# State and tap rows issued behind the channel rows, their product moved to GpSimd, and three small steps of the one-core decoder kernel moved to later places

## The chip, the cores and the metric

The kernel runs on one core of a Trainium2 chip. The metric is the device time of one execution in microseconds (us). Engines are named as in the profile: PE is TensorE, PEld its weight loads, DVE is VectorE, ACT is ScalarE, POOL is GpSimd, SP is SyncE, which issues most transfers. A name with q (SPq, POOLq) is the queue of that engine.

## The reference, cut to what matters

One layer of a hybrid decoder for 512 prompt tokens and 8 sample tokens (520 columns in all), all in fp32:

```python
xn = rmsnorm(x, norm1_g)
q, k, v, glu, gates = split(xn @ w_in)                  # w_in (1024, 8704)
u = glu_a * sigmoid(glu_b)                              # 1024 channels
c = causal_dwconv([state_conv | u], conv_w) + conv_b    # width 31
c = silu(layernorm(c)) @ w_conv_out
a = combine(dilated attention of 3 head groups; the sample queries read the caches) @ w_attn_out
h = x + (sigmoid(g_A) * a + sigmoid(g_C) * c) @ w_o
y = h + relu(rmsnorm(h) @ w_ff1)**2 @ w_ff2
```

For the eight sample tokens the convolution is a product of 30 stored rows (state_conv) with 30 rows of taps, summed over the rows. Their attention scores are products of one query with the stored keys, summed over 64 elements ("dots" below), then a softmax over 323 keys for each of 64 pairs of token and head ("sample softmax").

## The kernel before, in words

**Units.** Every product with a weight matrix is cut into units of 128 output channels. A unit's weights (512 KB) are loaded by SP into one of two buffers `w_raw`, rounded by ACT into `w_high` (`cast`, L1047), and the rest `w_low` is made by DVE (`split`, L1349). PE then does three products of 8 k-tiles and two column halves, 48 matmuls of 260 columns (L702). SP loads unit n+2 once `split` of unit n is done; ACT casts unit n+2 once PE has finished unit n. The GLU part has 16 units, then come four blocks of 11 units for q, k, v and gate channels (each `qkv_pair`, `act_pair`, `dve_pair`), 8 units `U_CGATE`, 8 `U_COUT`, and the rest.

**The start.** SP issues the prompt rows, the gain, the weights of units 0 and 1, then the channel rows: `chan_rows`, 31 rows of taps in one transfer (L483) and four vectors (L485). Then come the weights of unit 2, behind `split` of unit 0. POOL builds constants and then issues sixteen transfers, eight of `state_rows` and eight of `tap_rows` (L1669, L1670), 120 KB each in pieces of 256 bytes. PE transposes x and does units 0 and 1 in column halves: unit 0 half 0, unit 1 half 0, then the transposes of the channel rows (L738, wait on `chan_in`), unit 0 half 1, unit 1 half 1. ACT copies the transposed rows into `chan` (L1088). Behind that copy ACT's next work is the cast of unit 2, and DVE has seven small operations on constants (L1409 to L1420) ahead of its split of unit 2.

**Sample convolution.** DVE multiplies `state_rows` by `tap_rows` in step 9 of the 16 GLU steps (L1449), and sums the rows in step 11 (L1452). PE and later DVE use the sum. POOL goes on to its later work behind `sconv` 6, the end of that.

**Dots.** In each of the last three of the four blocks DVE does, at steps 0, 1, 2, the product of keys and queries, the sum of it, and both for the third group (L1266, L1270). They stand behind the square split (`sq_low`, L1306) and ahead of `norm(i - 1)` (L1289 to L1297). PE starts the projection of step 3 when `norm(0)` is done, that of step 4 when `norm(1)` is done.

**Sample softmax.** In the `U_CGATE` loop PE transposes the scores behind unit 2 (L806, which waits for `centred`, all eight subtractions of the mean, L1471). Behind unit 3 it sums the squares (L798, waits for `csq_sum`, L1479). DVE takes the minimum in step 3 (L1482), ACT the exponential at the end of its step 3 (L1131), DVE the reciprocal and the scaling at the end of its step 4 (L1517, L1519), and PE transposes the probabilities behind unit 6 (L814, waits for `s_pn`). On ACT, step 4 goes on with SiLU and rounding of three channel tiles (`ln_silu`), each later step with three or two more. On DVE, steps 5 to 7 begin, behind their split, with `c_part` of these tiles (L1246), which needs ACT's rounding.

All orders are written out by hand, engine by engine. The diff touches the GLU start and the `U_CGATE` loop on PE and ACT, `dve_pair` and both of DVE's loops, and POOL's start.

Of the kernel before, what the change touches and what calls it, by code (L numbers as in the profile page):

```python
# [49 lines left out]
ALU = mybir.AluOpType  # L50
# [8 lines left out]
TS = 8  # L59
# [25 lines left out]
U_GLU = 0  # L85
# [29 lines left out]
def build_step(nc, x_prompt, x_sample, cache_k1, cache_v1, cache_k2, cache_v2, cache_k3, cache_v3,  # L115
# [13 lines left out]
    with ctx:  # L129
# [170 lines left out]
        def pair(n):  # L300

            return ps[:, 2 * n:2 * n + 2, 0:HT]
# [381 lines left out]
        def _(pe):  # L684
# [48 lines left out]
            x_transposes(3)  # L733
            x_transposes(4)
            unit(U_GLU + 1, 0, 0, pair(1), x_high, x_low, hs=(0,))
            pe.wait_ge(chan_in, 16 * 5)
            for k in range(KT):
                mm = pe.transpose(ps[:, 5, k * NCV:(k + 1) * NCV], chan_rows[:, k * P:(k + 1) * P], ident[0:NCV, 0:NCV])  # L738
            mm.then_inc(chan_tr, 1)
            pe.wait_ge(x_low_done, 5)  # L740
            unit(U_GLU, 0, 0, pair(0), x_high, x_low, hs=(1,)).then_inc(unit_done, 1)
            unit(U_GLU + 1, 0, 0, pair(1), x_high, x_low, hs=(1,)).then_inc(unit_done, 1)
            pe.wait_ge(chan_done, 1)
            unit(U_GLU + 2, 0, 0, pair(2), x_high, x_low).then_inc(unit_done, 1)
# [32 lines left out]
            for j in range(8):  # L777
                if j == 1:
                    pe.wait_ge(o_norm, 2 + 8)
                unit(U_CGATE + j, 0, 0, tile(j, 0, 0), x_high, x_low).then_inc(unit_done, 1)  # L780
                if j == 0:
                    pe.wait_ge(gate_copied, 2 + 8)
                    pe.wait_ge(c_summed, 1 + KT)
                    for h in range(2):
                        for odd in range(2):
                            mm = pe.matmul(ps[:, 4 + h, 0:HT], ones[:, :], c_sum[:, odd, h * HT:(h + 1) * HT], start=odd == 0, stop=odd == 1)
                    mm.then_inc(mean_done, 1)
                if j == 1:
                    pe.wait_ge(tb_free, 2 + 4 * TB_PER_T)
                    for k in range(KT):  # L790
                        mm = pe.transpose(ps[0:CW - 1 + TS, 6 + k // 4, (k % 4) * P:(k % 4 + 1) * P],
                                          u_in[:, k, TP:UW], ident[:, :])
                    mm.then_inc(ut_done, 1)
                if j == 3:
                    pe.wait_ge(csq_sum, KT - 1)
                    pe.wait_ge(ut_copied, 1)
                    for h in range(2):
                        mm = pe.matmul(ps[:, 6 + h, 0:HT], ones[:, :], ln_sq[:, 0, h * HT:(h + 1) * HT], start=True, stop=True)  # L798
                    mm.then_inc(var_done, 1)
                if j == 2:  # L800
                    pe.wait_ge(s_red, 2 * NB)
                    pe.wait_ge(centred, KT)
                    at = 0
                    for g in range(G):
                        n = SROWS[g]
                        mm = pe.transpose(ps[0:64, 4, at:at + n], s_score[0:n, g, :], ident[0:n, 0:n])  # L806
                        at += n
                    mm.then_inc(s_tr, 1)
                if j == 6:
                    pe.wait_ge(s_pn, 1)  # L810
                    at = 0
                    for g in range(G):
                        n = SROWS[g]
                        mm = pe.transpose(ps[0:n, 5, g * 64:(g + 1) * 64], s_prob[:, at:at + n], ident[0:64, 0:64])  # L814
                        at += n
                    mm.then_inc(s_ptr, 1)
# [225 lines left out]
        def _(act):  # L1042
# [69 lines left out]
            for j in range(8):  # L1112
                cast(U_CGATE + j + 2, 0, 0)
                done(U_CGATE + j, 0, 0)
                if j == 1:
                    act.wait_ge(s_red, 2 * NB)
                if j == 6:
                    act.wait_ge(gates_stored, 64)
                act.activation(halves(gate_c[:, j, :]), pair(j % 2), ACT.Copy).then_inc(tile_free, 1)
                if j == 1:  # L1120
                    act.wait_ge(ut_done, 1)
                    act.activation(state_out[:, :].rearrange("r (h c) -> r h c", h=2), ps[0:CW - 1 + TS, 6:8, :], ACT.Copy).then_inc(ut_copied, 1)
                if j == 3:
                    act.wait_ge(var_done, 1)
                    act.activation(halves(ln_rstd[:, :]), ps[:, 6:8, 0:HT], ACT.Ln, bias=eps_col[:, :]).then_inc(ln_sd, 1)
                    act.wait_ge(ln_sd, 1)
                    act.activation(ln_rstd[:, :], ln_rstd[:, :], ACT.Exp, scale=-0.5).then_inc(ln_rs, 1)
                    act.wait_ge(row_step, 3)
                    act.activation(row_mix[:, 0:2, :], row_mix[:, 0:2, :], ACT.Exp).then_inc(row_exp, 1)
                    act.wait_ge(s_mx, 1)  # L1130
                    act.activation(s_prob[:, :], ps[0:64, 4, 0:SKEYS], ACT.Exp, scale=-1.0, bias=s_small[0:64, 4:5],  # L1131
                                   accum_out=s_small[0:64, 6:7]).then_inc(s_exp, 1)
                if j in (4, 5, 6):
                    if j == 6:
                        act.wait_ge(row_w_done, 1)
                    for k in range(3 * (j - 4), min(3 * (j - 3), KT)):
                        ln_silu(act, k)
                if j in (0, 1):
                    for k in range(4 * j, 4 * (j + 1)):
                        ln_square(k)  # L1140
# [107 lines left out]
        def dve_pair(dve, split, tt, t2, glu_taps):  # L1248
# [51 lines left out]
            for i in range(8):  # L1300
                split(U_QKV + PER_T * t2 + i + 2, 2 * PER_T, tt)
                if i < 6:
                    dve.wait_ge(sq_done, cnt(6, i + 1))
                    dve.tensor_copy(sq_high[:, i % 2, :], square[:, i % 2, :]).then_inc(sq_high_done, 1)
                    dve.wait_ge(sq_high_done, cnt(6, i + 1))
                    dve.tensor_tensor(sq_low[:, i % 2, :], square[:, i % 2, :], sq_high[:, i % 2, :].bitcast(F32),  # L1306
                                      ALU.subtract).then_inc(sq_split, 1)
                    if i == 0 and t == 0:
                        glu_taps(KT)
                    if t and i < 3:  # L1310
                        dots(t - 1, i)
                if 1 <= i <= 6:
                    norm(i - 1)
                taps(i)
            taps(8)

# [28 lines left out]
        def _(dve):  # L1345
# [92 lines left out]
            for u in range(16):  # L1438
                split(U_GLU + u + 2, 0, 0)
                n = u // 2  # L1440
                if u % 2:
                    dve.wait_ge(glu_sig_done, n + 1)
                    dve.tensor_tensor(halves(u_in[:, n, CW - 1:UW]), pair(u % 4 - 1), halves(glu_sig[:, n % 2, :]), ALU.mult).then_inc(u_done, 1)
                    dve.wait_ge(u_done, n + 1 + 2)
                    glu_taps(n)
                if u == 9:
                    dve.wait_ge(state_in, 16 * TS)
                    dve.wait_ge(tap_rows_in, 16 * TS)
                    dve.tensor_tensor(state_rows[:, :, :], state_rows[:, :, :], tap_rows[:, :, :], ALU.mult).then_inc(sconv, 1)  # L1449
                if u == 11:  # L1450
                    dve.wait_ge(sconv, 1)
                    dve.tensor_reduce(state_sum[:, :], state_rows[:, :, :].rearrange("p r e -> p e r"), AX.X, ALU.add).then_inc(sconv, 1)  # L1452
# [13 lines left out]
            for j in range(8):  # L1466
# [5 lines left out]
                if j in (1, 2):  # L1472
                    for n in range(4 * j - 4, 4 * j if j == 1 else 4 * j - 1):
# [3 lines left out]
                        if made:  # L1477
                            dve.wait_ge(csq_sum, made)
                        dve.tensor_tensor(ln_sq[:, a, :], ln_sq[:, a, :], ln_sq[:, b, :], ALU.add).then_inc(csq_sum, 1)  # L1479
                if j == 3:  # L1480
                    dve.wait_ge(s_tr, 1)
                    dve.tensor_reduce(s_small[0:64, 4:5], ps[0:64, 4, 0:SKEYS], AX.X, ALU.min).then_inc(s_mx, 1)  # L1482
                    dve.wait_ge(ln_rs, 1)
                if j in (3, 4):
                    for k in range(4 * (j - 3), 4 * (j - 2)):
# [15 lines left out]
                if j == 4:  # L1501
# [10 lines left out]
                        for y in range(2):  # L1512
                            w = dve.scalar_tensor_tensor(row_w[:, y, b, :], row_mix[:, y, :], quarter[:, b:b + 1], total, ALU.mult, ALU.mult)
                    w.then_inc(row_w_done, 1)
                if j == 4:
                    dve.wait_ge(s_exp, 1)
                    dve.reciprocal(s_small[0:64, 7:8], s_small[0:64, 6:7]).then_inc(s_rs, 1)  # L1517
                    dve.wait_ge(s_rs, 1)
# [107 lines left out]
        def _(pool):  # L1626
# [29 lines left out]
            for half in range(2):  # L1656
                hp = slice(half * E, (half + 1) * E)
                for g in range(G):
# [6 lines left out]
                                    pattern=[[-NB, HEADS], [0, E]], channel_multiplier=1))  # L1665
            pool.affine_select(out=by_head_sel, in_=by_head_sel, compare_op=ALU.is_ge, fill=0.0, base=NB - 1,
                               pattern=[[NB, HEADS], [0, E]], channel_multiplier=-1).then_inc(sel_done, 1)
            for b in range(TS):
                pool.dma_start(state_rows[b * 16:(b + 1) * 16, :, :], state_conv[0, b].rearrange("r (q e) -> q r e", e=E)).then_inc(state_in, 16)  # L1669
                pool.dma_start(tap_rows[b * 16:(b + 1) * 16, :, :], conv_w[0, 0:CW - 1].rearrange("r (q e) -> q r e", e=E)).then_inc(tap_rows_in, 16)  # L1670

            def cache_tile(src, g):

# [166 lines left out]
```

## Time and profile before

| what | value |
|---|---|
| median of 3 runs | 1025.25 us (1023.96 to 1025.38) |
| the profiled execution | 1024.54 us |
| its span in the trace | 1022.8 us |
| PE busy | 996.0 us (97%) |
| DVE busy | 606.1 us (59%) |
| ACT busy | 418.3 us (41%) |
| POOL busy | 150.4 us (15%) |
| mean granted TensorE clock | 0.994 of full speed |

Busy is the time in which an engine executes; what is left of the span it waits. Times inside the trace are counted from the start of the span. The profiled execution took 1.7 us more than its span, and 0.7 us less than the median.

### The profile page before, as it was taken

What the parts mean: (1) busy time and instruction counts of PE and PEld (TensorE: products, weight loads), DVE (VectorE), ACT (ScalarE), POOL (GpSimd) and SP (SyncE); (2) the same over time, 40 slices, a digit from 0 to 9 for tenths busy, and PEclk for the clock granted to TensorE, in tenths of its full rate; (3) what the DMA queues carried; (4) which work ended last, traced back from release to release, by engine and by line L of the source; (5) the groups of instructions that cost most, each with busy time, mean ns of one, the idle gap of its engine ahead of it and who ended that gap; (6) DMA issues with size and microseconds to landing.
All of it is one profiled execution on the core that took longest, in us unless ns stands there. A gap on an engine that the chain in (4) does not pass through costs nothing.

```text
span 1022.8 us, 21085 instructions
## 1 busy us (share of the span) xinstructions
PE 996.0 (97%) x8342; PEld 973.0 (95%) x8342; DVE 606.1 (59%) x905; ACT 418.3 (41%) x698; POOL 150.4 (15%) x227
## 2 busy tenths in 40 slices
PE   7599999999999999999999999999999999999998
PEld 7599999999999999989989999999999999999998
DVE  5367878988879878898845545644422234442221
ACT  5122234644644563465733544445421134542221
POOL 8000010330241042036210222200000000000110
PEclk9799999999999999999999999999999999999999
DMA  9722587689489489755755233544443434434442
GB/s 204 105 86 82 152 288 250 205 220 325 134 219 341 152 218 317 204 133 160 209 169 181 78 90 110 165 133 146 127 151 123 152 126 137 140 128 150 145 144 72
DMA packets 174127, 170.53 MB, mean 167 GB/s; under 512 B 8660, under 2 KB 163620, under 8 KB 171349
## 3 DMA queue, kind: packets, MB, share of 16 engines
q1 hardware_dynamic: 163016, 137.50, 42.6%
q0 software_dynamic: 11040, 32.05, 12.9%
q8 instruction: 48, 0.79, 0.3%
q14 instruction: 23, 0.19, 0.1%
HBM read 160.17 MB, written 64.86 MB: 220 GB/s over the span
## 4 chain that ended last, share of the span: by engine, by line
PE 84%; DVE 8%; DMA 4%; ACT 2%; issue 1%; SPq 0%; ACTq 0%; DVEq 0%
PE ps L702 76%; DMA w_raw<-in_w_in_dram 4%; DVE w_low L1349 2%; DVE conv L1242 2%; PE ps L642 2%; PE ps L629 1%; DVE k L1266 1%; ACT w_high L1047 1%; PE ps L616 1%; PE ps L598 1%; DVE s_score L1270 1%; PE ps L591 1%; PE ps L620 1%; DMA x_tok<-in_x_prompt_dram 1%; PE ps L831 1%
## 5 line engine op out<-in xcount | busy, mean ns | idle before, releaser
L1349 DVE TENSOR_TENSOR w_low<-w_raw,w_high 128x1024 fp32r<-128x1024 f32 x152 | 193.8, 1275 | 320.7 <-ACT w_high L1047 320.5
L1047 ACT ACTIVATE w_high<-w_raw 128x1024 fp32r<-128x1024 f32 x152 | 160.8, 1058 | 451.4 <-PE ps L702 410.3
L702 PE MATMUL ps<-x_high,w_high 128*128 128x260 f32 x1600 | 331.9, 287 | 6.0 <-DVE qk L1289 2.8
L702 PE MATMUL ps<-x_high,w_low 128*128 128x260 f32 x1600 | 325.7, 283 | 0.0
L702 PE MATMUL ps<-x_low,w_high 128*128 128x260 f32 x1600 | 325.2, 283 | 0.0
L702 PEld LDWEIGHTS ps<-x_high,w_high 128*128 128x128 f32 x1600 | 248.5, 189 | 11.5 <-issue 3.7
L702 PEld LDWEIGHTS ps<-x_high,w_low 128*128 128x128 f32 x1600 | 248.5, 189 | 0.0
L702 PEld LDWEIGHTS ps<-x_low,w_high 128*128 128x128 f32 x1600 | 248.2, 189 | 0.0
L1242 DVE SCALAR_TENSOR_TENSOR conv<-u_in,chan,conv 128x512 f32<-128x512 f32 x240 | 163.5, 746 | 0.2
L702 PE MATMUL ps<-hid_high,w_high 128*128 128x260 f32 x512 | 103.6, 284 | 0.0
L702 PE MATMUL ps<-hid_high,w_low 128*128 128x260 f32 x512 | 103.1, 283 | 0.0
L702 PE MATMUL ps<-hid_low,w_high 128*128 128x260 f32 x512 | 102.9, 283 | 0.0
L702 PEld LDWEIGHTS ps<-hid_high,w_high 128*128 128x128 f32 x512 | 78.8, 188 | 0.2
L702 PEld LDWEIGHTS ps<-hid_high,w_low 128*128 128x128 f32 x512 | 78.9, 188 | 0.0
L702 PEld LDWEIGHTS ps<-hid_low,w_high 128*128 128x128 f32 x512 | 78.8, 188 | 0.0
L1803 POOL DMA_DIRECT2D out_dram<-y_tok x6 | 4.8, 792 | 350.0 <-ACT ys_tok L1214 350.0
L702 PE MATMUL ps<-c_high,w_high 128*128 128x260 f32 x256 | 51.9, 284 | 0.0
L702 PE MATMUL ps<-c_low,w_high 128*128 128x260 f32 x256 | 51.6, 283 | 0.0
L702 PE MATMUL ps<-c_high,w_low 128*128 128x260 f32 x256 | 51.4, 282 | 0.0
L702 PEld LDWEIGHTS ps<-c_high,w_high 128*128 128x128 f32 x256 | 39.4, 188 | 1.1 <-issue 1.1
L1598 DVE TENSOR_TENSOR hid_low<-hid,hid_high 128x520 f32 (+1 forms) x32 | 22.4, 701 | 29.2 <-ACT hid_high L1202 29.2
L702 PEld LDWEIGHTS ps<-c_low,w_high 128*128 128x128 f32 x256 | 39.4, 188 | 0.0
(246 smaller groups left out, 1059.1 us busy)
## 6 DMA issues: line engine op xcount, KB each, us to landing
w_raw<-in_w_in_dram SPq DMA_DIRECT2D x68, 512.0 KB, 4.8
w_raw<-in_w_ff_dram SPq DMA_DIRECT2D x64, 512.0 KB, 4.0
out_dram<-in_cache_v_dram SPq DMA_DIRECT2D x64, 256.0 KB, 6.1
out_dram<-in_cache_k_dram SPq DMA_DIRECT2D x64, 256.0 KB, 4.0
out_dram<-in_cache_k_dram SPq DMA_DIRECT2D x8, 1022.0 KB, 7.3
out_dram<-in_cache_v_dram SPq DMA_DIRECT2D x8, 1022.0 KB, 11.0
k<-in_cache_k_dram POOLq DMA_DIRECT2D x8, 512.0 KB, 9.8
q<-new_qkv POOLq DMA_DIRECT2D x8, 512.0 KB, 8.7
```

The lines of the kernel that those rows point to most:

```text
L591: mm = pe.matmul(ps[:, nb, 0:HT], head_ones_r[:, :], part[:, i % 2, h * HT:(h + 1) * HT], start=part is sq_high, stop=part is sq_low)
L598: mm = pe.transpose(ps[:, nb, blk * P:(blk + 1) * P], src[:, blk * P:(blk + 1) * P], ident[:, :])
L616: mm = pe.matmul(ps[:, hh, 2 * P - n:2 * P], qk[hp, 0, here], qk[hp, 3, k0:k0 + n], start=True, stop=True)
L620: mm = pe.matmul(ps[:, hh, (g + 1) * P:(g + 2) * P], qk[hp, g, here], qk[hp, 3 + g, here], start=True, stop=True)
L629: mm = pe.transpose(ps[:, nb, n * P:(n + 1) * P], probs[:, hh, n * P:(n + 1) * P], ident[:, :])
L642: mm = pe.matmul(ps[hp, nb, here], v_tok[:, kb, g, hp], probs_t[:, hh, n * P:(n + 1) * P], start=first, stop=last)
L702: mm = pe.matmul(out[:, h, :], w[:, k, n0:n0 + P], x[:, k0 + k, h * HT:(h + 1) * HT], start=(first and k == 0 and n == 0), stop=(last and ...
L831: mm = pe.matmul(ps[32 * b:32 * (b + 1), 4 + half, :], s_prob_t[0:n, g, 4 * half + b, :], v_tiles[g][0:n, 4 * half + b, :], start=g == 0, ...
L1047: act.activation(w_high[a % 2][:, :, :], w_raw[a % 2][:, :, :], ACT.Copy).then_inc(cast_done, 1)
L1242: dve.scalar_tensor_tensor(dst, src, w, dst, ALU.mult, ALU.add).then_inc(tap_done, 1)
L1349: dve.tensor_tensor(w_low[a % 2][:, :, :], w_raw[a % 2][:, :, :], w_high[a % 2][:, :, :].bitcast(F32), ALU.subtract).then_inc(split_done, 1)
L1598: dve.tensor_tensor(hid_low[:, n, :].rearrange("p o c -> p (o c)"), hid[:, j % 2, :], hid_high[:, n, :].bitcast(F32).rearrange("p o c -> p ...
```

## The change

Four edits. PE transposes the channel rows one half unit later. POOL waits for the channel rows before it issues the state and tap rows, and multiplies them itself once they have landed; DVE's product is gone. In `dve_pair` the dots stand behind the norm, with the same conditions. The sample softmax moves one step: PE's transposes of the scores behind unit 3 (and behind the sum of squares, which stands ahead of them in the code), DVE's minimum to step 4 behind the split and ahead of the scaling, ACT's exponential to step 4 ahead of `ln_silu`, DVE's reciprocal and scaling to step 5, where they stand behind `c_part`.

```diff
             unit(U_GLU + 1, 0, 0, pair(1), x_high, x_low, hs=(0,))
+            pe.wait_ge(x_low_done, 5)
+            unit(U_GLU, 0, 0, pair(0), x_high, x_low, hs=(1,)).then_inc(unit_done, 1)
             pe.wait_ge(chan_in, 16 * 5)
             for k in range(KT):
                 mm = pe.transpose(ps[:, 5, k * NCV:(k + 1) * NCV], chan_rows[:, k * P:(k + 1) * P], ident[0:NCV, 0:NCV])
             mm.then_inc(chan_tr, 1)
-            pe.wait_ge(x_low_done, 5)
-            unit(U_GLU, 0, 0, pair(0), x_high, x_low, hs=(1,)).then_inc(unit_done, 1)
...
-                if j == 2:
+                if j == 3:
                     pe.wait_ge(s_red, 2 * NB)
...
                     act.activation(row_mix[:, 0:2, :], row_mix[:, 0:2, :], ACT.Exp).then_inc(row_exp, 1)
+                if j == 4:
                     act.wait_ge(s_mx, 1)
...
-                    if t and i < 3:
-                        dots(t - 1, i)
                 if 1 <= i <= 6:
                     norm(i - 1)
+                if t and i < 3:
+                    dots(t - 1, i)
                 taps(i)
...
-                if u == 9:
-                    dve.wait_ge(state_in, 16 * TS)
-                    dve.wait_ge(tap_rows_in, 16 * TS)
-                    dve.tensor_tensor(state_rows[:, :, :], state_rows[:, :, :], tap_rows[:, :, :], ALU.mult).then_inc(sconv, 1)
...
-                if j == 3:
+                if j == 4:
                     dve.wait_ge(s_tr, 1)
                     dve.tensor_reduce(s_small[0:64, 4:5], ps[0:64, 4, 0:SKEYS], AX.X, ALU.min).then_inc(s_mx, 1)
+                if j == 3:
                     dve.wait_ge(ln_rs, 1)
...
-                if j == 4:
+                if j == 5:
                     dve.wait_ge(s_exp, 1)
                     dve.reciprocal(s_small[0:64, 7:8], s_small[0:64, 6:7]).then_inc(s_rs, 1)
...
+            pool.wait_ge(chan_in, 16 * 5)
             for b in range(TS):
                 pool.dma_start(state_rows[b * 16:(b + 1) * 16, :, :], ...).then_inc(state_in, 16)
                 pool.dma_start(tap_rows[b * 16:(b + 1) * 16, :, :], ...).then_inc(tap_rows_in, 16)
+
+            pool.wait_ge(state_in, 16 * TS)
+            pool.wait_ge(tap_rows_in, 16 * TS)
+            pool.tensor_tensor(state_rows[:, :, :], state_rows[:, :, :], tap_rows[:, :, :], ALU.mult).then_inc(sconv, 1)
```

## Rows read from the trace of the kernel before

**Rows 1.** Who waited for whom, TensorE: total us, times, longest us.

```profile
PE ps L702 <- DVE qk L1289: 2.8, 3, 1.0
```

**Rows 2.** The chain that ended last, its start: start us, us, what.

```profile
16.31 27.04 DMA w_raw<-in_w_in_dram
...
44.63 1.24 DVE w_low L1349
46.00 57.90 PE ps L702 x480
```

**Rows 3.** Timeline of TensorE: start, us, what, idle before and releaser.

```profile
35.54 1.07 PE L738 MATMUL ps<-ident,chan_rows 35*128 35x35 f32 x8 [9.51 <-DMA chan_rows<-in_norm_g_dram]
```

**Rows 4.** Windows: stretch, its length, busy us by engine, PEclk, DMA share, GB/s.

```profile
30.00:35.00 5.00, 0.00 (x0) 0.00 (x0) 0.00 (x0) 0.00 (x0) 0.00 (x0) 0.61 1.09 104
35.00:41.00 6.00, 5.46 (x28) 5.39 (x29) 1.82 (x7) 0.41 (x1) 0.00 (x0) 0.50 0.84 113
```

**Rows 5.** DMA queues between 26 and 34 us: packets, MB, share of 16 engines.

```profile
q0 software_dynamic: 294, 0.75, 101.7%
q1 hardware_dynamic: 12, 0.03, 2.8%
```

**Rows 6.** DMA queues between 36 and 40 us.

```profile
q1 hardware_dynamic: 969, 0.49, 83.3%
```

**Rows 7.** Instructions by tile, state_rows: POOL's issues, duration min/median/max ns, first and last start.

```profile
L1669 POOL DMA_DIRECT2D state_rows<-in_state_conv_dram x8: 622/627/673, 12.6 to 21.3; - x8
```

**Rows 8.** By tile, the first four loads of w_raw: issues, then issue to landing.

```profile
L470 SPq DMA_DIRECT2D w_raw<-in_w_in_dram x4: 390/1542/3907, 3.7 to 20.5; - x4
...
DMA to landing us min/median/max: 9.3/18.0/27.0
```

**Rows 9.** Timeline of VectorE behind the channel copy.

```profile
37.09 0.23 DVE L1409 CAST head_ones_r<-head_ones 128x128 fp32r<-128x128 f32 x1 [12.99 <-ACT chan L1088]
...
38.85 0.19 DVE L1420 TENSOR_REDUCE quarter<-ident 32x4 f32<-32x32 f32 x1
```

**Rows 10.** Timeline: VectorE's splits at two places, GpSimd beside the second.

```profile
65.85 1.22 DVE L1349 TENSOR_TENSOR w_low<-w_raw,w_high 128x1024 fp32r<-128x1024 f32 x1
...
217.70 3.67 DVE L1349 TENSOR_TENSOR w_low<-w_raw,w_high 128x1024 fp32r<-128x1024 f32 x1 [3.79 <-ACT w_high L1047]
...
217.71 2.56 POOL L1712 TENSOR_TENSOR c_sum<-c_sum,conv 128x520 f32<-128x520 f32 x2
```

**Rows 11.** Timeline around step 1 of the second block: the dots' sum, then TensorE.

```profile
227.44 2.28 DVE L1270 TENSOR_REDUCE s_score<-k 128x32 f32<-128x2048 f32 x1
...
230.44 0.39 PE L702 MATMUL ps<-x_high,w_high 128*128 128x260 f32 x1 [0.95 <-DVE qk L1289]
```

**Rows 12.** Timeline of TensorE, VectorE and ScalarE in the U_CGATE loop.

```profile
483.19 0.44 PE L806 MATMUL ps<-ident,s_score 128*64 128x128 f32 x3 [0.84 <-DVE conv L1471]
...
507.47 0.39 PE L814 MATMUL ps<-ident,s_prob 64*128 64x64 f32 x3
...
486.66 2.16 DVE L1479 TENSOR_TENSOR ln_sq<-ln_sq 128x520 f32<-128x520 f32 x3
...
492.17 0.48 DVE L1482 TENSOR_REDUCE s_small<-ps 64x1 f32<-64x323 f32 x1
...
497.19 1.23 DVE L1349 TENSOR_TENSOR w_low<-w_raw,w_high 128x1024 fp32r<-128x1024 f32 x1 [0.60 <-ACT w_high L1047]
...
504.98 0.38 DVE L1519 TENSOR_SCALAR s_prob<-s_prob,s_small 64x323 f32<-64x323 f32 x1
...
506.42 1.91 DVE L1246 TENSOR_TENSOR c_low<-conv,c_high 128x520 fp32r<-128x520 f32 x3
...
494.24 0.51 ACT L1131 ACTIVATE s_prob<-ps,s_small 64x323 f32<-64x323 f32 x1
...
497.67 1.28 ACT L941 ACT_TABLE_LOAD   x1
...
503.13 1.04 ACT L1047 ACTIVATE w_high<-w_raw 128x1024 fp32r<-128x1024 f32 x1
```

## The prediction

> **What bounds the kernel now.** I read the page first: PE is busy for 97% of the span, so only what makes PE wait or run slowly is worth anything. Then who waited for whom on TensorE, the chain of waits, and the timelines around each place that the diff touches; last the DMA queues at the start, since the diff moves sixteen transfers there.
>
> The largest wait of the whole kernel is at the start: PE stands still for 9.51 us until the channel rows have landed at about 35.5 us [rows 3], from 26.0 us on. In that pause the granted clock falls: 0.61 on average from 30 to 35 us, and 0.50 (the 1.2 GHz level) from 35 to 41 us, while PE does the transposes and the two half units [rows 4]. Then PE waits again: unit 2's weights were issued at 16.31 and took 27.04 us to land, so that it starts only at 46.00 [rows 2]. From there PE runs through, ten units in 57.90 us, 5.79 each. So 20.0 us pass between 26.0 and 46.00 for work that lasts about 5.8 (two half units) and 0.8 (transposes, an estimate at full clock from the 1.07 of rows 3).
>
> Why are both transfers late? Between 26 and 34 us queue q0, POOL's, fills the DMA engines (101.7%) with 294 packets, while q1, SP's, gets 12 packets through [rows 5]. q0 carries the state and tap rows, sixteen issues of about 0.63 us from 12.6 us on [rows 7]. As soon as the channel rows are in, q1 moves 969 packets in four microseconds [rows 6]: that is a weight load which had been waiting. The last two of the first four loads were issued by 20.5 us [rows 8].
>
> Two small waits are in reach of the diff too: three times about 0.95 us for `norm(0)` [rows 1, 11], and 0.84 us at the score transposes [rows 12].
>
> **Edit 1, the start (a gain of 12.4 us).** The channel rows are issued long before POOL's flood now begins, and nothing but x and two weight loads is ahead of them. In the stretch of rows 5 a packet of theirs went by every 8/12 = 0.67 us; at 2.8% of sixteen engines for 8 us, 3.6 us for 12 packets, one takes 0.30 us itself. For 31 rows the 0.67 make 20.7 us (what we see), the 0.30 make 9.3. From about 14 us that is a landing between 20 and 24 us. PE now has unit 0 half 1 to do first, from 26.0 to 28.9, so it finds them there. Then transposes to 29.7, unit 1 half 1 to 32.6. ScalarE's copy and VectorE's constants follow the transposes: before, VectorE began at 37.09, 1.55 after PE began the transposes, and was done at 39.04 [rows 3, 9], 1.95 later. Now it begins at about 30.25 (1.35 after 28.9 at full clock), is free at 32.2, splits unit 2 in 1.24 and PE starts 0.13 behind [rows 2]: 33.6 instead of 46.00, with a new wait of 1.0 us for that split. This needs unit 2's weights by 30.2, when ScalarE is free to cast them: issued at 16.31, they have the queue to themselves until the flood's first packets at about 22 to 25 us. Unit 3's weights, issued at 20.5, are needed by 36.9 (39.4, when unit 3 starts, less cast, split and gaps, 2.5).
>
> The Trainium skill ("DMA: Bandwidth & Descriptors", section "Why a DMA increments its semaphore by 16 and not by 1") says that a transfer uses the largest number of engines up to 16 that divides its slowest dimension; 31 rows would all go to one engine. The trace agrees in kind: one packet in 0.67 us is what one engine alone would do.
>
> **What the flood hits instead (a loss of 0.4).** It starts with the landing of the channel rows, eight to ten microseconds later than before, takes 16 x 0.63 = 10 us to issue and about 20 us of all engines, so it ends at 44 to 48 us. Beside it stand the weights of units 4 and 5, issued at about 33.5 and 35. Unit 4's are due at 42.6 (45.1 less 2.5). Rows 6 say that q1 gets a load through in 4 us against the tail of the flood, rows 8 that it can take 27.0. Without the channel rows ahead of them I take the nearer, rows 6, and 0.4 us for chance. The bounds are 0 and a wait of PE until the flood is over: landing 48, start 50.5, 5.4 us late.
>
> **Edit 2, the product on POOL (a loss of 1.5).** VectorE loses a 128x1920 product in step 9, but that step had slack: unit 12 follows unit 11 without a wait inside the ten units of 57.90 us [rows 2]. So nothing is gained. On POOL, 128x520 takes 2.56/2 = 1.28 us [rows 10], so 1920 elements take 4.3 to 4.7 us. The rows show that it isn't free for VectorE: a split beside two such sums took 3.67 us instead of 1.22 [rows 10], 2.45 lost in 2.56. The product falls at 45 to 52 us, when VectorE does split, GLU product and eight taps for unit 5's step. Before, the split behind such a stretch ended at 67.07 [rows 10], and PE needed it at 46.00 + 4 x 5.76 = 69.0: slack 2.0. If VectorE loses all of 4.5 us, PE waits 2.5; if the product falls into VectorE's idle time, 0. I take 1.5, nearer to full overlap.
>
> The Trainium skill ("SBUF — State Buffer", "Who interferes with whom") says that a VectorE instruction with two SBUF inputs and a GpSimd one that reads SBUF share a port that one of them holds for its whole length. The trace agrees: 3.67 is 1.22 plus nearly the whole 2.56.
>
> **Edit 3, dots behind the norm (a gain of 2.8).** In step 1 the sum of 2.28 us stood ahead of `norm(0)`, and PE waited 0.95 for it [rows 11]. Now the norm is done 2.2 us earlier, and PE goes straight on; three blocks, 2.8 in all [rows 1]. Behind it the step 2 dots move behind `norm(1)`, which only helps unit 4; the split of step 3 comes some 0.1 us later than ScalarE's cast allows, covered by a whole unit. POOL's next key load is issued 0.5 to 1.5 us later and is needed some 70 us on. Bounds: 2.8 and 2.0 (if something else holds PE for 0.3 each).
>
> **Edit 4, the sample softmax (a loss of 2.4).** Front end: PE no longer waits 0.84 at 483.19, so unit 3 would start at 482.35 and end at 488.1. But the sum of squares needs VectorE's adds, done at 486.66 + 2.16 = 488.82 [rows 12], which hang on VectorE and ScalarE alone. PE waits 0.7 there, and has the score transposes still to do: unit 4 starts where it started. Gain 0, at best 0.3.
>
> Back end: ScalarE reached the table load for SiLU at 497.67. Now the exponential stands ahead of it, and waits for VectorE's minimum, which stands behind the split of 497.19: 498.34 + 0.48 = 498.82 [rows 12]. Exponential and its accumulator take 0.7, so the table load starts at 499.6, 1.9 late. ScalarE has no gap from there to the cast of 503.13, which becomes 505.1; with 1.04 the cast ends at 506.15, the split at 507.4 (1.22). Behind it come three `c_part`, 1.91 [rows 12], to 509.3, then reciprocal and scaling, 0.52, to 509.8. PE wants `s_pn` at 507.47 [rows 12], where before it was done at 504.98 + 0.38 = 505.36. So PE waits 2.4 us, and what follows (unit 7, the next cast, which waits for unit 7) moves with it. Bounds: 0 if the order on ScalarE bites less, 3.0.
>
> **The sum** against the profiled execution: 1024.54 - 12.4 + 0.4 + 1.5 - 2.8 + 2.4 = 1013.6. The median is 0.7 above that execution: 1014.3, said as 1014.
>
> **The rivals.**
> A, the above: 1011 to 1017. Chance 0.58.
> B, a weight load is still caught. One of units 3 to 5 takes 18 to 27 us as the slower half of rows 8. Unit 3, issued at 20.5, would land at 38.5 to 47.5 and start at 41 to 50 instead of 51.8 as before, with up to 2.9 us lost to the half clock behind a long pause (rows 4: 5.7 us at half speed). For unit 4 the 5.4 above, with the clock up to 8. That makes 1017 to 1023, middle 1020. For it: 12 packets against 294 in rows 5. Against it: those 12 are packets of 4 KB of the channel rows, and rows 6. Chance 0.18.
> The skill's first page named above, section "Queues, rings and completion order", has each engine alternate between queues packet by packet; with that, a weight load beside the flood is slow, which is B.
> C, the softmax chain or POOL's product costs PE nothing: 1010 to 1012, middle 1011. For it: my times of edit 4 rest on 2 us of order on ScalarE. Chance 0.11.
> D, slower: the channel rows are slow by themselves and land near 35 us still. Then the flood starts at 35 and ends at about 60, unit 4's weights (issued at 40) land there, and unit 4 starts at 62 to 67 where it started at 57.6: 5 to 9 late, plus 2.9 for the clock, plus 1.5, with -0.4 of edits 3 and 4. 1032 to 1038. It decides if they land after about 30 us. Against it: the 0.30 of a packet. Chance 0.07.
> E, no change: the start's transfers land as before, in sum within 2 us of 1025: 0.06.
>
> **Chances.** 0.2% of this time is 2.05 us, about what a measurement of this kernel can tell from no change. Faster by more: A, C and most of B, 0.86. Within: 0.06. Slower: 0.08. The range has A, C and most of B: 1010 to 1021.5.
>
> **What would show it.** The wait at L738 gone and PE's clock at 1.00 through 26 to 46 us; unit 2 starting near 33.6 behind VectorE's split; q0 full from about 23 to 46; casts of units 4 and 5 not waiting for a transfer; POOL's product near 4.5 us, a tap or split beside it lengthened; no wait on `qk` L1289; a wait of about 0.7 at the sum of squares, and of about 2.4 at the transposes of `s_prob`, with the SiLU table load at +1.9. Wrong it would be if a cast of units 3 to 5 waits for its load, or if the channel rows land after 29 us.

## The result, and the profile after

The changed kernel takes 1021.84 us, the median of 20 runs (1020.17 to 1026.93), against 1025.14 of the kernel before beside it. The ratio is 0.9971, 95% interval 0.9964 to 0.9978: 3.3 us faster, where 11 were forecast. The measured time lies just above the predicted range of 1010 to 1021.5. The profiled execution took 1022.29 us, 2.25 less than that of before.

First the waits of TensorE on others, in the changed kernel (us in all, times, longest). A wait on DVE L1350 is one on a split; the wait for the channel rows is gone, and one of 6.8 us for a split has come.

```profile
PE ps L702 <- DVE w_low L1350: 8.5, 3, 6.8
PE ps L814 <- DVE s_prob L1517: 2.1, 1, 2.1
PE ps L798 <- DVE ln_sq L1476: 0.7, 1, 0.7
PE ps L702 <- DVE qk L1298: 0.7, 2, 0.4
```

Then TensorE's timeline at the start. It answers to [rows 2, 3]: the transposes find their rows there, unit 2 starts at 33.51 instead of 46.00, and unit 4 at 52.05, behind a wait, where two units of 5.79 from 46.00 gave 57.58 before.

```profile
28.79 0.68 PE L740 MATMUL ps<-ident,chan_rows 35*128 35x35 f32 x8
...
33.51 0.48 PE L702 MATMUL ps<-x_high,w_high 128*128 128x260 f32 x2 [0.97 <-DVE w_low L1350]
...
52.05 0.80 PE L702 MATMUL ps<-x_high,w_high 128*128 128x260 f32 x2 [6.79 <-DVE w_low L1350]
```

The chain that ended last says what unit 4 waited for: its weights were issued at 33.56 and landed 15.16 us later. Cast and split follow, and then eight units in 48.97 us, where ten took 57.90 before.

```profile
33.56 15.16 DMA w_raw<-in_w_in_dram
...
48.82 1.06 ACT w_high L1047
49.91 2.10 DVE w_low L1350
...
52.05 48.97 PE ps L702 x384
```

The DMA queues in four stretches: 22 to 24, 24 to 34, 34 to 44 and 44 to 49 us. They answer to [rows 5, 6]. In the second q1 has no row: no load is issued in it until 33.56.

```profile
q1 hardware_dynamic: 932, 0.47, 78.6%
q0 software_dynamic: 39, 0.13, 33.1%
...
q0 software_dynamic: 364, 0.93, 106.5%
...
q0 software_dynamic: 356, 0.90, 103.6%
q1 hardware_dynamic: 28, 0.01, 2.1%
...
q1 hardware_dynamic: 1992, 1.01, 105.5%
q0 software_dynamic: 9, 0.00, 1.4%
```

Three states differ here. Up to 24 us q1 gets unit 3's weights through, while the first state and tap rows set in. From 34 to 44 the sixteen transfers, all issued by 31.35, have the engines: 356 packets of q0 go by and 28 of q1, although unit 4's load has stood in q1 since 33.56. When q0 is empty, both waiting loads go through in five microseconds. In the kernel before, the 969 packets of q1 [rows 6] went by in a stretch in which q0 had only 36, that is behind its flood and not beside it. The other row of that view, from the kernel before, says so:

```profile
q0 software_dynamic: 36, 0.06, 15.2%
```

TensorE's windows (the columns are those of [rows 4]) show what the pause costs beyond itself.

```profile
41.00:46.00 5.00, 4.26 (x36) 4.05 (x34) 0.00 (x0) 0.00 (x0) 0.00 (x0) 1.00 1.07 97
46.00:52.00 6.00, 0.00 (x0) 0.00 (x0) 2.09 (x2) 2.61 (x3) 4.23 (x1) 0.63 0.56 139
52.00:58.00 6.00, 5.95 (x28) 5.95 (x29) 5.96 (x9) 0.00 (x0) 0.00 (x0) 0.51 0.60 175
```

Behind the pause the six microseconds to 58 run at a granted clock of 0.51, the 1.2 GHz level. Eight units at 5.79 would be 46.3; they took 48.97, so the clock cost 2.6.

Product, split and POOL's wait, from the timelines of GpSimd and VectorE:

```profile
21.35 0.67 POOL L1668 DMA_DIRECT2D state_rows<-in_state_conv_dram  x1 [8.66 <-DMA chan_rows<-in_norm_g_dram]
...
46.68 4.23 POOL L1673 TENSOR_TENSOR state_rows<-state_rows,tap_rows 128x1920 f32<-128x1920 f32 x1 [15.32 <-DMA tap_rows<-in_conv_w_dram]
...
49.91 3.22 DVE L1350 TENSOR_TENSOR w_low<-w_raw,w_high 128x1024 fp32r<-128x1024 f32 x2 [11.47 <-ACT w_high L1047]
```

The `x2` row holds two splits; the chain above has the first at 2.10 instead of 1.23. The product stood beside it, and unit 4 lost 0.9 of its 6.8 to that.

Last the sample softmax, TensorE's, ScalarE's and VectorE's timelines, to be held against [rows 12]:

```profile
484.40 1.14 PE L798 MATMUL ps<-ln_sq,ones 128*128 128x260 f32 x4 [0.75 <-DVE ln_sq L1476]
...
505.23 0.40 PE L814 MATMUL ps<-ident,s_prob 64*128 64x64 f32 x3 [2.09 <-DVE s_prob L1517]
...
494.45 0.53 ACT L1132 ACTIVATE s_prob<-ps,s_small 64x323 f32<-64x323 f32 x1 [1.20 <-DVE s_small L1479]
...
495.09 1.28 ACT L941 ACT_TABLE_LOAD   x1
...
500.56 1.04 ACT L1047 ACTIVATE w_high<-w_raw 128x1024 fp32r<-128x1024 f32 x1
...
501.63 1.23 DVE L1350 TENSOR_TENSOR w_low<-w_raw,w_high 128x1024 fp32r<-128x1024 f32 x1 [0.76 <-ACT w_high L1047]
502.78 0.69 DVE L1247 TENSOR_TENSOR c_low<-conv,c_high 128x520 fp32r<-128x520 f32 x1
...
504.79 0.38 DVE L1517 TENSOR_SCALAR s_prob<-s_prob,s_small 64x323 f32<-64x323 f32 x1
```

Counted on TensorE, the changed kernel is ahead of the other by 12.5 us at unit 2, 5.5 at unit 4, and 2.9 at the end of the ten units (101.02 and 103.90). At the score transposes it is 4.5 ahead: unit 3 ended at 483.65 (484.40 less its wait), where the prediction has 488.1 for the kernel before. At the transposes of the probabilities it is 2.2 ahead (505.23 and 507.47), and 2.3 at the end of the span (1020.5 and 1022.8).

### The profile page after: what moved, and what is told of

It is laid out like the page before. It is cut to its first block, busy times and chain, and to the rows that moved or that the text cites. A ratio compares the mean times of both kernels' runs of the same rounds, so it can differ in the third digit from the quotient of the medians.

```text
span 1020.5 us, 21085 instructions
## 1 busy us (share of the span) xinstructions
PE 996.2 (98%) x8342; PEld 973.0 (95%) x8342; DVE 604.6 (59%) x904; ACT 418.5 (41%) x698; POOL 155.4 (15%) x228
## 4 chain that ended last, share of the span: by engine, by line
PE 78%; DVE 9%; DMA 6%; ACT 4%; issue 2%; SPq 0%; ACTq 0%; DVEq 0%
PE ps L702 71%; DMA w_raw<-in_w_in_dram 6%; DVE w_low L1350 3%; DVE conv L1243 2%; ACT w_high L1047 2%; PE ps L642 2%; PE ps L629 1%; PE ps L616 1%; PE ps L591 1%; PE ps L620 1%; DMA x_tok<-in_x_prompt_dram 1%; PE ps L598 1%; PE ps L831 1%; DVE xn_tok L1375 1%; DVE k L1267 0%
## 5 line engine op out<-in xcount | busy, mean ns | idle before, releaser
L1350 DVE TENSOR_TENSOR w_low<-w_raw,w_high 128x1024 fp32r<-128x1024 f32 x152 | 194.5, 1281 | 326.9 <-ACT w_high L1047 326.8
## 6 DMA issues: line engine op xcount, KB each, us to landing
out_dram<-in_cache_k_dram SPq DMA_DIRECT2D x8, 1022.0 KB, 6.9
out_dram<-in_cache_v_dram SPq DMA_DIRECT2D x8, 1022.0 KB, 11.1
```

The costliest lines, as they stand in the source:

```text
L1350: dve.tensor_tensor(w_low[a % 2][:, :, :], w_raw[a % 2][:, :, :], w_high[a % 2][:, :, :].bitcast(F32), ALU.subtract).then_inc(split_done, 1)
```

## The experiments

Each was timed in five rounds beside the kernel before; ratios carry their 95% interval.

**The parts.** The start alone (edits 1 and 2; VectorE's product is left out, which the cut diff does not show):

```diff
+            pe.wait_ge(x_low_done, 5)
+            unit(U_GLU, 0, 0, pair(0), x_high, x_low, hs=(1,)).then_inc(unit_done, 1)
             pe.wait_ge(chan_in, 16 * 5)
...
+            pool.wait_ge(chan_in, 16 * 5)
             for b in range(TS):
...
+            pool.tensor_tensor(state_rows[:, :, :], state_rows[:, :, :], tap_rows[:, :, :], ALU.mult).then_inc(sconv, 1)
```

> The kernel before with edits 1 and 2 alone (POOL waits for the channel rows, PE's transposes one half unit later, product on POOL). Theory (the flood of state and tap rows catches unit 4's load): PE waits some 6.8 us ahead of unit 4 and runs at half clock behind it, 2.9 us are left of the 12.4, so 1022.2 us or a ratio of 0.997. Rival (the start gives its 12.4 and the rest is lost further on): 1013, ratio 0.988.

1020.67 us, ratio 0.9961 (0.9949 to 0.9973). Its trace has unit 4's wait again, 6.5 us. So the start with all its consequences is worth 4.4 us, not the 10.5 of the forecast (12.4 less 0.4 and 1.5), and most of what went missing is already missing here.

The same with the product left on VectorE in step 9 (edit 1 alone, `dve.tensor_tensor` kept, `pool.tensor_tensor` left out):

```diff
+            pool.wait_ge(chan_in, 16 * 5)
             for b in range(TS):
```

> The kernel before with edit 1 alone: POOL waits for the channel rows, PE's transposes one half unit later, the product stays on VectorE. Against start_only (1020.7), which has the product on POOL. Theory: the product on POOL held VectorE's split of unit 4 for 0.9 us and nothing else, so this is 0.9 us faster, 1019.8. Rival (the product on VectorE costs PE time in step 9, now that PE comes earlier): 1021 or more.

1019.72 us, 0.9951 (0.9938 to 0.9965). The medians differ by 0.9, but the intervals overlap, and the two traces show less than that. The longest wait on a split is 5.2 us instead of 6.5. Load and split of unit 4, from the chains of the kernel with the product on GpSimd and of the one with it on VectorE:

```profile
33.57 15.33 DMA w_raw<-in_w_in_dram
...
50.09 1.62 DVE w_low L1349
...
33.63 14.45 DMA w_raw<-in_w_in_dram
...
49.27 1.24 DVE w_low L1349
```

The split is 0.4 shorter, and the load landed 0.8 sooner. The 0.4 is the product's; the 0.8 is not explained.

The dots alone:

```diff
-                    if t and i < 3:
-                        dots(t - 1, i)
                 if 1 <= i <= 6:
                     norm(i - 1)
+                if t and i < 3:
+                    dots(t - 1, i)
```

> The kernel before with the dots behind the norm and nothing else. Theory: the three waits of 0.95 us go, two waits of 0.4 us come, in blocks 3 and 4; 2.0 to 2.8 us faster, ratio 0.9975. Rival (the dots' delay is given back by later loads): ratio 0.999 to 1.000.

1023.05 us, 0.9982 (0.9973 to 0.999): 2 us. The three waits of [rows 1] are gone from its trace. TensorE's row below, from its waits, shows what came instead, at the last operation of `norm`.

```profile
PE ps L702 <- DVE qk L1297: 1.1, 3, 0.4
```

Three waits of 0.4 take back 1.1 of the 2.8. In the changed kernel there are two; TensorE's, VectorE's and ScalarE's timelines of the first say where it is from, a cast that waited for its load and pushed split and norm back:

```profile
334.97 0.51 PE L702 MATMUL ps<-x_high,w_high 128*128 128x260 f32 x2 [0.37 <-DVE qk L1298]
...
331.51 1.23 DVE L1350 TENSOR_TENSOR w_low<-w_raw,w_high 128x1024 fp32r<-128x1024 f32 x1 [3.98 <-ACT w_high L1047]
...
330.41 1.06 ACT L1047 ACTIVATE w_high<-w_raw 128x1024 fp32r<-128x1024 f32 x1 [6.13 <-DMA w_raw<-in_w_in_dram]
```

The softmax alone:

```diff
-                if j == 2:
+                if j == 3:
                     pe.wait_ge(s_red, 2 * NB)
...
+                if j == 4:
                     act.wait_ge(s_mx, 1)
...
-                if j == 4:
+                if j == 5:
                     dve.wait_ge(s_exp, 1)
```

> The kernel before with the sample softmax one step later and nothing else. Theory: PE waits 0.75 us at the sum of squares instead of 0.84 at the score transposes, and 2.1 us for the scaled probabilities; 2.2 us slower, ratio 1.002. Rival (PE's waits there are taken from waits further on): ratio 1.000.

1028.82 us, 1.0046 (1.0032 to 1.0061). A loss of 3.8 us, more than either theory had. The trace shows 2.7 of wait on the probabilities and 0.8 at the sum of squares, where before 0.8 stood at the score transposes. That is what the span of this execution has, 2.8 more than before (1025.6 and 1022.8); it was the fastest of six. What the paced kernels say of the rest stands further down.

**What in the softmax costs.** One line moved: VectorE's reciprocal and scaling stand ahead of `c_part` in step 5, not behind it.

```diff
                 if j == 5:
                     dve.wait_ge(s_exp, 1)
                     dve.reciprocal(s_small[0:64, 7:8], s_small[0:64, 6:7]).then_inc(s_rs, 1)
...
                 if j >= 5:
                     dve.wait_ge(row_w_done, 1)
```

> The kernel before with the sample softmax one step later, but VectorE's reciprocal and scaling ahead of the three c_part of step 5 instead of behind them. Theory (the order on VectorE makes PE wait): of the 2.7 us wait 1.9 go, some 0.8 stays; 1025.8 to 1027, ratio 1.001 to 1.002. Rival (ScalarE's late SiLU is what costs, through the split of unit 7): as soft_only, ratio 1.004.

1025.32 us, 1.0000 (0.9991 to 1.0009). The wait falls from 2.7 to 0.2:

```profile
PE ps L814 <- DVE s_prob L1493: 0.2, 1, 0.2
```

So the loss needs the place behind three `c_part` on VectorE. ScalarE's delay alone costs almost nothing, and the move gains nothing either. Whether the place behind `c_part` would cost anything without ScalarE's delay was not run.

**TensorE's order alone,** without POOL's wait:

```diff
+            pe.wait_ge(x_low_done, 5)
+            unit(U_GLU, 0, 0, pair(0), x_high, x_low, hs=(1,)).then_inc(unit_done, 1)
             pe.wait_ge(chan_in, 16 * 5)
...
-            pe.wait_ge(x_low_done, 5)
-            unit(U_GLU, 0, 0, pair(0), x_high, x_low, hs=(1,)).then_inc(unit_done, 1)
```

> The kernel before with only PE's channel transposes one half unit later. Theory: the channel rows still land at 35.5 us, PE's wait shrinks from 9.5 to 6.6 us, but unit 2 still waits for its load (43.4 us), so 0 to 0.3 us faster, ratio 1.000. Rival (the channel rows alone bound the start): 2.9 us faster, ratio 0.997.

1027.05 us, 1.0018 (1.0009 to 1.0026), which neither theory had. Its timeline and windows:

```profile
35.70 1.06 PE L740 MATMUL ps<-ident,chan_rows 35*128 35x35 f32 x8 [6.74 <-DMA chan_rows<-in_norm_g_dram]
45.92 0.77 PE L702 MATMUL ps<-x_high,w_high 128*128 128x260 f32 x2 [4.51 <-DVE w_low L1349]
...
41.00:46.00 5.00, 0.49 (x5) 0.31 (x3) 1.28 (x2) 2.20 (x3) 0.00 (x0) 0.77 0.05 12
46.00:52.00 6.00, 6.00 (x33) 6.00 (x34) 4.58 (x6) 0.41 (x1) 0.00 (x0) 0.63 0.62 179
```

The last of these windows in the kernel before:

```profile
46.00:52.00 6.00, 6.00 (x50) 6.00 (x51) 4.64 (x6) 0.49 (x1) 0.00 (x0) 1.00 0.62 179
```

Unit 2 starts at 45.92, as before (46.00), since its weights set that. But half a unit that stood between the transposes and unit 2 now lies ahead of them. TensorE idles for 4.5 us directly ahead of unit 2, where it idled for 1.3, and unit 2 runs at a clock of 0.63 instead of 1.00. Six microseconds at 0.63 are 2.2 lost. Work was moved from a place where it kept the clock up. The gain of the start is thus POOL's wait, not this order.

**The flood in pieces.** The changed kernel, with one pair of state and tap transfers per GLU unit:

```diff
             for b in range(TS):
+                pool.wait_ge(unit_done, b + 4)
                 pool.dma_start(state_rows[b * 16:(b + 1) * 16, :, :], ...).then_inc(state_in, 16)
```

> The changed kernel, with POOL issuing one state and one tap transfer behind each unit from unit 1 on instead of sixteen in a row. Theory (the flood in one piece caught unit 4's load): PE's wait of 6.8 us and the half clock behind it (2.6 us) go, 1012.5 us, ratio to the kernel before 0.988. Rival (small packets slow every weight load beside them, spread or not): PE waits some us at several of units 3 to 10, 1018 to 1022.

1014.43 us, 0.9892 (0.9877 to 0.9907), 1.9 more than the theory's 1012.5. The same bytes in the same form, issued from 33.2 to 74.9 us, and no weight load is caught:

```profile
PE ps L702 <- DVE w_low L1350: 1.6, 3, 0.8
```

That is 7.4 us less than the changed kernel (1021.84). Of the weight loads issued between 20 and 110 us none needs more than 10.5 us to land.

**Is it the start, or the piece?** The changed kernel with one wait ahead of the loop, so that all sixteen transfers leave in one piece at 57 us:

```diff
+            pool.wait_ge(unit_done, 8)
             for b in range(TS):
                 pool.dma_start(state_rows[b * 16:(b + 1) * 16, :, :], ...).then_inc(state_in, 16)
```

> The changed kernel with all sixteen state and tap transfers held back until two more thirds of the GLU start are past (one wait ahead of the loop, for four units later than in the paced kernel's first pair, at about 57 us) and then issued in one piece, as in the changed kernel. Theory 1 (any weight load issued beside a piece of sixteen such transfers waits until they are over, wherever it stands): the transfers fill the queue from 57 to about 80 us, the load issued at about 57 or 63 lands at 80 to 84, where TensorE wants it cast at 66 to 72. One wait of 8 to 14 us on w_low, the granted clock down behind it, 1023 to 1029 us against 1014.4 of the paced kernel. Theory 2 (what was caught was the start: the loads of the first units, issued into a queue that is already behind, and a later piece has room): waits on w_low of 1 to 2 us in sum as when paced, 1014 to 1016 us.

1024.85 us, 1.0002 (0.9991 to 1.0013): theory 1. The load issued at 66.12 took 19.11 us, and the wait is the longest on a split in any of these kernels. Chain, and TensorE's timeline:

```profile
66.12 19.11 DMA w_raw<-in_w_in_dram
...
86.43 2.95 DVE w_low L1350
...
89.42 0.80 PE L702 MATMUL ps<-x_high,w_high 128*128 128x260 f32 x2 [9.72 <-DVE w_low L1350]
```

The queues from 59 to 61 (q1 has no row), from 61 to 64 and from 66 to 79 us, in the same kernel:

```profile
q0 software_dynamic: 95, 0.24, 94.5%
...
q1 hardware_dynamic: 826, 0.42, 102.5%
q0 software_dynamic: 23, 0.03, 10.0%
...
q0 software_dynamic: 451, 1.14, 100.2%
q1 hardware_dynamic: 116, 0.06, 6.9%
```

The load issued at 59.16, when three transfers were out, gets through: it stands still for two microseconds, then nearly all of it goes by while q0 stands still, although GpSimd had issued more transfers by then. In these rows the two queues take turns in bulk, not packet beside packet. The next load, issued when fifteen of the sixteen were out, gets its first packets after 77 us. So it went with units 3 and 4 in the changed kernel. The piece of sixteen catches a load wherever it stands.

**The best version, and what is in it.** Paced, dots and product as in the change, TensorE's order and the softmax as in the kernel before, whose lines are these:

```diff
             pe.wait_ge(chan_in, 16 * 5)
...
             pe.wait_ge(x_low_done, 5)
             unit(U_GLU, 0, 0, pair(0), x_high, x_low, hs=(1,)).then_inc(unit_done, 1)
...
                 if j == 2:
                     pe.wait_ge(s_red, 2 * NB)
```

> As paced, with the sample softmax where it was before and PE's transposes of the channel rows where they were before. Theory: the softmax gives back its 2.2 to 3 us, and the earlier transposes take away the 0.97 us wait ahead of unit 2, as the channel rows land at 21 us, before PE is ready for them at 26: 1009, ratio 0.985. Rival (POOL's product now falls into VectorE's busy steps): 1011 to 1012.

1009.14 us, 0.984 (0.9827 to 0.9854). It beats both kernels, the one before by 16 us.

The same with TensorE's order of the change:

```diff
+            pe.wait_ge(x_low_done, 5)
+            unit(U_GLU, 0, 0, pair(0), x_high, x_low, hs=(1,)).then_inc(unit_done, 1)
             pe.wait_ge(chan_in, 16 * 5)
```

> The paced kernel with the sample softmax left as before; TensorE's transposes of the channel rows one half unit later, as in the change. It differs from the best kernel so far (1009.1 us) in that order alone. Theory 1 (once the channel rows are early, the order is worth little: it costs the wait of 0.77 us ahead of unit 2 that the best kernel doesn't have, and saves nothing, since the rows are there in either order): 1009.5 to 1010.5 us, and the softmax is worth 4 to 5 us in this kernel. Theory 2 (the order gives the waiting DMA three microseconds more and so saves a wait and clock): below 1009. If the softmax is worth only the 3.0 us that it showed alone against the order of VectorE left as it was: 1011.5.

1010.25 us, 0.9854 (0.9841 to 0.9867). The order gains nothing once the channel rows are early: this trace has a wait of 0.8 us ahead of unit 2 that the best version lacks. The medians differ by 1.1, and the intervals overlap. This kernel and the paced one differ in the softmax alone: 4.2 us.

And this kernel with the product on VectorE in step 9:

```diff
+                if u == 9:
+                    dve.wait_ge(state_in, 16 * TS)
+                    dve.wait_ge(tap_rows_in, 16 * TS)
+                    dve.tensor_tensor(state_rows[:, :, :], state_rows[:, :, :], tap_rows[:, :, :], ALU.mult).then_inc(sconv, 1)
```

> As the one before it, with the 128x1920 product on VectorE in step 9 as before, not on GpSimd. Theory 1 (the product on GpSimd costs 0.9 us only where a split that TensorE waits for stands beside it; paced, it falls where VectorE has slack): the same within 0.5 us. Theory 2 (it costs its 0.9 us anywhere): 0.9 us faster than the one before it. If step 9 of VectorE has no room for the 4 us, since the transfers land later now: 1 to 3 us slower, with a wait on w_low about 80 us.

1010.23 us, 0.9861 (0.9846 to 0.9875). The medians do not differ, as theory 1 has it; the intervals are too wide to exclude 0.9 us.

**Why the softmax costs more than its wait: open in part.** The paced kernel's trace has the same wait on the probabilities as the changed one, 2.1 us, ending at 496.34, and these windows:

```profile
492.00:496.00 4.00, 2.26 (x19) 2.06 (x18) 3.22 (x6) 3.94 (x7) 1.60 (x3) 1.00 0.28 70
496.00:500.00 4.00, 3.66 (x18) 3.54 (x19) 2.65 (x4) 3.94 (x6) 0.91 (x2) 0.57 0.72 225
```

Behind the wait the clock is granted at 0.57 for four microseconds: 4 x 0.43 = 1.7 lost. Wait and clock together are 3.8; the spans of the paced kernel and of the one with the softmax as before differ by 4.1 (1013.1 and 1009.0). But three other profiled executions have such a wait, and none of them lost clock behind it: the changed kernel, the one with the piece at 57 us (2.1 us each) and the softmax alone (2.7 us). The changed kernel's window:

```profile
504.00:508.00 4.00, 2.77 (x23) 2.71 (x24) 2.62 (x6) 3.94 (x7) 0.03 (x1) 1.00 0.86 276
```

The mean clocks of the other executions do not settle it. Of the paced kernel's four, three had 0.998 and one 1.000, and that one took 1014.41 us, within the 1013.37 to 1014.86 of the others. With the softmax alone, the three at a mean clock of 0.993 took 1027.37 to 1029.85; the kernel before at the same mean clock took 1024.16 to 1027.30. So the clock explains one profile of four. What makes the medians 3.8 and 4.2 where most traces show 2.1 to 2.8 stays open.

## Why the prediction was wrong, step by step

**Edit 1, the start: right.** -12.4 was forecast, and 12.5 measured; unit 2 at 33.6 and 33.51, its new wait 1.0 and 0.97, the channel rows between 20 and 24 and at 21.3. What made it was POOL's wait; TensorE's order alone is a loss of 2.0. That the landing came out right is partly luck. It was worked out from twelve packets of the channel rows in [rows 5], 0.30 us each; but the 0.03 MB of that row are seven packets of 4 KB, and the trace has five of four bytes beside them. By seven, a row takes about 0.5 us, and the same working gives a landing at about 29, close to where the prediction sees rival D decided. Without the flood most of the rows took 0.16 us each in the changed kernel.

**What the flood hits instead: the step that failed.** It was sized at a loss of 0.4, and it took 6.8 of wait (0.9 of that by the product beside the split) and 2.6 of clock, 9.4 in all. The bound stood in the text: landing at 48, measured 48.7; up to 5.4 late, with clock up to 8. The flood's length (over at 44 to 48; 44) and unit 4's due time (45.1; 45.26) were right too. The choice between the ends was wrong. It rested on [rows 6], read as a load that gets through against the tail of the flood; q0's row of the same stretch, 36 packets, was left out, and it says that the flood was over. The row that showed a load beside the flood was [rows 5], 12 packets against 294, and [rows 8] with 27.0. They were set aside, because the 12 belonged to the channel rows. But between 26 and 34 us not one packet of 512 bytes, the size of the weights' packets, went by in the kernel before. From 20.7 to 25.3 us 960 of them had, of the 1024 of unit 2; the other 64 and all of unit 3, whose load was issued at 20.5 and took 24.4 us, came after 34. So a load beside the flood stood still there too. Rival B describes the result: 1017 to 1023, measured 1021.84.

**Edit 2, the product: right in kind, too large.** 1.5 was forecast; the split ahead of unit 4 was 0.9 longer in the changed kernel and 0.4 in the start alone, whose median is 0.9 above that with the product on VectorE (the intervals overlap); no difference was measured where the flood is paced. The product took 4.23 (4.3 to 4.7 forecast), at 46.68 (45 to 52).

**Edit 3, the dots: nearly right.** 2.8, with 2.0 as the other bound. The waits at `norm(0)` went as forecast, and two of 0.4 came behind casts that waited for a load; 2.0 by the medians of the dots alone.

**Edit 4, the softmax: right in this trace, too small by the medians.** 2.4 forecast, with waits of about 0.7 and 2.4; measured 0.75 and 2.09, 2.2 of shift. But the isolated comparisons say 3.8 and 4.2, and the clock behind the wait explains that in one profile only. The prediction's chain has two parts. ScalarE's delay was forecast at 1.9 and came so (the table load at 495.09, where 497.67 less the lead of 4.5 gives 493.17). The other part is the 1.91 of `c_part` on VectorE, and taking that out alone ends the loss.

**The sum** of what the trace shows, 1024.54 - 12.5 + 6.8 + 2.6 - 1.6 (from 2.9 ahead at 101 us to 4.5 ahead of the softmax) + 2.2 = 1022.0, against 1022.29. With the 0.4 of the forecast in place of the 9.4 it would be 1013.0.

**The other rivals.** C (softmax and product free) and D (channel rows slow by themselves) fell: both costs are there, and the rows landed at 21.3. E fell with D.

The Trainium skill ("DMA: Bandwidth & Descriptors", section "Queues, rings and completion order") has each engine alternate between queues packet by packet. The prediction took it for rival B, "slow". The traces do not show such alternation: 356 packets of q0 went by and 28 of q1 in ten microseconds, in all of which a load stood issued in q1. It pointed the right way, but the load wasn't slowed, it was shut out. Whether its work had reached the engines' queues by then, no row shows.

## What to carry to other kernels

When transfers are moved, look up beside each row of a queue what the other queue did in the same stretch: a load that was fast behind a flood says nothing of one beside it. A large transfer on another queue that isn't urgent is issued in pieces, one per unit of work; here that was worth more than moving it (7.4 us beside 4.4). And a wait of TensorE is priced with the clock that is granted behind it: 2.6 us behind 6.8 of wait here, and 1.7 behind 2.1 in one profile of three.

## What the runs showed of the hardware

- q0, loaded with sixteen transfers in pieces of 256 bytes, shut q1 out: 28 packets against 356 in ten microseconds, 116 against 451 in thirteen others. A load issued before the first or behind the third of the sixteen got through, the second of them in a turn of its own (no packet against 95, then 826 against 23). What gives one queue its turn stays open; other sizes of pieces weren't tried.
- Pauses of TensorE and the granted clock behind them: 6.8 us, then 0.51 for six microseconds; 4.5 us, then 0.63 for six; 2.1 us, then 0.57 for four in one profile and 1.00 in two others; 2.7 us, then 1.00.
- GpSimd's 128x1920 product took 4.23 us. A split of 1.23 that began beside it took longer by nearly what was left of the product: 0.87 of 1.00 in the changed kernel, 0.39 of 0.54 in the start alone, 1.72 of 1.85 in the kernel with the piece at 57 us.
